# A ring of 21 weight units in all eight expert turns, and turns of 64 and 96 slots in another order

### Which function is being tuned?

```python
def moe_swiglu(h, router_w, router_b, w_gate, w_up, w_down):    # h: (1, 256, 1024)
    ht = h.reshape(Bn * S, D)
    logits = (ht @ router_w).astype(jnp.float32) + router_b.astype(jnp.float32)
    top_val, top_idx = lax.top_k(logits, TOP_K)                 # TOP_K = 2
    gates = jax.nn.softmax(top_val, axis=-1)
    combine = jnp.sum(jax.nn.one_hot(top_idx, N_EXPERTS, dtype=jnp.float32) * gates[..., None], axis=1)
    out = jnp.zeros_like(ht)
    for e in range(N_EXPERTS):                                  # 8 experts
        out = out + combine[:, e:e + 1] * swiglu(ht, w_gate[e], w_up[e], w_down[e])
    return out.reshape(Bn, S, D)
# w_gate, w_up: (8, 1024, 3584), w_down: (8, 3584, 1024); swiglu = (silu(h @ w_gate) * (h @ w_up)) @ w_down
```

### Which lines change?

The ring of the expert turns has 21 places. Fourteen are the old ring; the seven others (`late`) lie in the memory of `whi`, `wlo`, `xhi`, `xlo`, `hhi` and `hlo`, and their first loads wait for the last split product of the dense parts (`half_done` at `2 * MOE`). The further turns of 128 slots, which need the split tiles, keep 14 places. The order of the turns becomes half, three, half, three, half, three, three, half. Two semaphores of the gathers are merged into one.

```diff
-KINDS = ("half", "three", "three", "half", "three", "three", "half", "half")
+KINDS = ("half", "three", "half", "three", "half", "three", "three", "half")
+LATE = 7
...
+        def slot(self, u):
+            return u % (RING if self.further is not None else RING + LATE)
...
         def loads(self, u):
-            return 16 * ((MOE + u) // RING + 1) + self.turn * LOADS_PER
+            s = self.slot(u)
+            earlier = (MOE + s) // RING if s < RING else 0
+            if self.further is not None:
+                return 16 * (earlier + NE * ROUNDS + u // RING + 1) + self.further * LOADS_PER
+            return 16 * (earlier + self.turn * ROUNDS + u // (RING + LATE) + 1)
...
         ring = sb("ring", [P, RING, UNIT])
-        whi = sb("whi", [P, SPLITS, HALF], F32R)
-        wlo = sb("wlo", [P, SPLITS, HALF], F32R)
+        with ExitStack() as lent:
+            def lend(name, shape):
+                return lent.enter_context(nc.sbuf_tensor(name, shape, F32R))
+
+            whi = lend("whi", [P, SPLITS, HALF])
+            wlo = lend("wlo", [P, SPLITS, HALF])
+            xhi = lend("xhi", [P, DT, T])
+            xlo = lend("xlo", [P, DT, T])
+            hhi = lend("hhi", [P, 2, 512])
+            hlo = lend("hlo", [P, 2, 512])
+        late = sb("late", [P, LATE, UNIT])
...
+        def unit_rows(u, p):
+            if p is None:
+                return ring[:, u % RING, :]
+            s = p.slot(u - MOE)
+            return ring[:, (MOE + s) % RING, :] if s < RING else late[:, s - RING, :]
...
+        def unit_loaded(u, p):
+            s = p.slot(u)
+            return loaded[(MOE + s) % RING] if s < RING else late_loaded[s - RING]
...
-                    holder, n_ = (p, j - RING + 1) if j >= RING else (prev, j - RING + 1 + PER)
-                    if holder is None or holder.kind == "full":
-                        sp.wait_ge(lo_ready, 2 * (MOE + j - RING + 1) if holder is None else holder.halves(2 * n_))
+                    slots = RING if p.further is not None else RING + LATE
+                    if prev is None and j < RING:
+                        sp.wait_ge(lo_ready, 2 * (MOE + j - RING + 1))
+                    elif prev is None and j < slots:
+                        sp.wait_ge(half_done, 2 * MOE)
                     else:
-                        sp.wait_ge(half_read if holder.kind == "half" else three_read, holder.reads(n_))
-                    sp.dma_start(view(MOE + j, k), src).then_inc(loaded[(MOE + j) % RING], 16)
+                        if j >= slots:
+                            holder, n_ = p, j - slots + 1
+                        elif p.further is not None and prev.further is None:
+                            holder, n_ = prev, PER
+                        else:
+                            holder, n_ = prev, j - slots + 1 + PER
+                        if holder.kind == "full":
+                            sp.wait_ge(lo_ready, holder.halves(2 * n_))
+                        else:
+                            sp.wait_ge(half_read if holder.kind == "half" else three_read, holder.reads(n_))
+                    sp.dma_start(view(MOE + j, k, p), src).then_inc(unit_loaded(j, p), 16)
...
-                    mm.then_inc(three_gathered, 1)
+                    mm.then_inc(columns_gathered, 1)
...
-                    pe.wait_ge(loaded[(MOE + u) % RING], p.loads(u))
+                    pe.wait_ge(unit_loaded(u, p), p.loads(u))
```

More of the change, by code:

```diff
@@ L113, in build_trunk @@
     HALVES = 2 * PER
-    assert PER % RING == 0
+    assert PER % RING == 0 and PER % (RING + LATE) == 0
+    ROUNDS = PER // (RING + LATE)
     def wide_units(sc):
@@ L126, in build_trunk, with __init__ @@
     class Place:
-        def __init__(self, kind, turn, earlier, column):
-            self.kind, self.turn, self.column = kind, turn, column
+        def __init__(self, kind, turn, earlier, column, further=None):
+            self.kind, self.turn, self.column, self.further = kind, turn, column, further
             self.full, self.three, self.half = (earlier[k] for k in SLOTS)
+        def slot(self, u):
+            return u % (RING if self.further is not None else RING + LATE)
         def loads(self, u):
-            return 16 * ((MOE + u) // RING + 1) + self.turn * LOADS_PER
+            s = self.slot(u)
[3 more added lines that the diff above has]
+            return 16 * (earlier + self.turn * ROUNDS + u // (RING + LATE) + 1)
         def halves(self, n_):
@@ L154, in second @@
     def second(j):
-        return Place("full", NE + j, {**PLACED, "full": PLACED["full"] + j}, NE + j)
+        return Place("full", NE + j, {**PLACED, "full": PLACED["full"] + j}, NE + j, further=j)
     with ExitStack() as ctx:
@@ L335, in build_trunk @@
         loaded = [sem(f"loaded{s}") for s in range(RING)]
+        late_loaded = [sem(f"late_loaded{s}") for s in range(LATE)]
         hi_ready = sem("hi_ready")
@@ L434, in build_trunk @@
         half_turned = sem("half_turned")
-        first_gathered = sem("first_gathered")
         first_x = sem("first_x")
@@ L443, in build_trunk @@
         three_read = sem("three_read")
-        three_gathered = sem("three_gathered")
+        columns_gathered = sem("columns_gathered")
         three_x = sem("three_x")
@@ L486, in build_trunk, with view @@
         VECTORS, SMALL = 16 * (len(rows) + 1), 16 * (8 + FR // NH)
-        def view(u, k):
-            return ring[:, u % RING, :].rearrange("p (k n) -> p k n", k=k)
+        def unit_rows(u, p):
[3 more added lines that the diff above has]
+            return ring[:, (MOE + s) % RING, :] if s < RING else late[:, s - RING, :]
+        def view(u, k, p=None):
+            return unit_rows(u, p).rearrange("p (k n) -> p k n", k=k)
+        def unit_loaded(u, p):
+            s = p.slot(u)
+            return loaded[(MOE + s) % RING] if s < RING else late_loaded[s - RING]
         def half_shape(u):
@@ L495, in half_shape, with raw_half @@
             return (DT, P) if k == DT else (k // 2, UNIT // k)
-        def raw_half(u, h):
+        def raw_half(u, h, p=None):
             k, n_ = half_shape(u)
@@ L500, in raw_half @@
                 return view(u, DT)[:, :, h * P:(h + 1) * P]
-            return ring[:, u % RING, h * HALF:(h + 1) * HALF].rearrange("p (k n) -> p k n", k=k)
+            return unit_rows(u, p)[:, h * HALF:(h + 1) * HALF].rearrange("p (k n) -> p k n", k=k)
         def split_half(part, u, h):
@@ L544, in split_hi @@
             u, h = x // 2, x % 2
-            if h == 0:
-                eng.wait_ge(loaded[u % RING], 16 * (u // RING + 1) if p is None else p.loads(u - MOE))
+            if h == 0 and p is None:
+                eng.wait_ge(loaded[u % RING], 16 * (u // RING + 1))
+            elif h == 0:
+                eng.wait_ge(unit_loaded(u - MOE, p), p.loads(u - MOE))
             if x >= SPLITS:
                 eng.wait_ge(half_done, x - SPLITS + 1 if p is None else p.halves(x - 2 * MOE - SPLITS + 1))
-            eng.activation(split_half(whi, u, h), raw_half(u, h), ACT.Copy).then_inc(hi_ready, 1)
+            eng.activation(split_half(whi, u, h), raw_half(u, h, p), ACT.Copy).then_inc(hi_ready, 1)
         def split_lo(eng, x, p=None):
@@ L554, in split_lo @@
             eng.wait_ge(hi_ready, x + 1 if p is None else p.halves(x - 2 * MOE + 1))
-            eng.tensor_tensor(split_half(wlo, u, h), raw_half(u, h), split_half(whi, u, h).bitcast(F32),
+            eng.tensor_tensor(split_half(wlo, u, h), raw_half(u, h, p), split_half(whi, u, h).bitcast(F32),
                               ALU.subtract).then_inc(lo_ready, 1)
@@ L937, in gathered_columns @@
                 for h in range(2):
-                    s.wait_ge(three_gathered, 2 * p.three + h + 1)
+                    s.wait_ge(columns_gathered, 2 + 2 * p.three + h + 1)
                     s.activation(xt[:, 4 * h:4 * h + 4, :].rearrange("p k n -> p (k n)"),
@@ L945, in _ @@
             for h in range(2):
-                s.wait_ge(first_gathered, h + 1)
+                s.wait_ge(columns_gathered, h + 1)
                 s.activation(xs[:, :, 64 * h:64 * h + 64], bank[(7, 3)[h]][:, 0:256].rearrange("p (j n) -> p j n", n=64),
@@ L1400, in _ @@
                                        disp[:, t, 0:64], start=(t == 0), stop=(t == TT - 1))
-                mm.then_inc(first_gathered, 1)
+                mm.then_inc(columns_gathered, 1)
             def full_wide(p, at, sc, b, middle=None, taken=False):
@@ L1433, in half_wide @@
                             mm = pe.matmul(bank[b][64 * h:64 * h + 64, 0:w], xs[:, kk % 4, 64 * (kk // 4):64 * (kk // 4) + 64],
-                                           view(MOE + u, k)[:, r, w * h:w * h + w], start=(kk == 0), stop=(kk == DT - 1))
+                                           view(MOE + u, k, p)[:, r, w * h:w * h + w], start=(kk == 0), stop=(kk == DT - 1))
                     mm.then_inc(half_read, 1)
@@ L1465, in product @@
                             mm = pe.matmul(bank[b + part][m * q:m * q + m, 0:c], lhs,
```

(6 more changed lines are left out.)

### What did one profiled run look like?

How to read it: one execution, slowest core, us unless ns; L and a number is a source line. 1 busy time by engine, 2 the same in 40 slices (tenths; PEclk the granted TensorE clock), 3 DMA queues, 4 the chain that set the end, 5 groups by cost and what they waited for, 6 DMA issues and landing times.

```text
span 1287.7 us, 21501 instructions
## 1 busy us (share of the span) xinstructions
PE 1243.2 (97%) x9533; PEld 726.2 (56%) x9533; DVE 325.7 (25%) x545; ACT 265.2 (21%) x449; POOL 39.9 (3%) x72
## 2 busy tenths in 40 slices
PE   8999999998999999999999999999999999998877
PEld 8879999988888534344544533444453444342222
DVE  5976545566575300100010010010001000101000
ACT  6555444445434200000000000000000001000001
POOL 6400000000000000000000000000000000000000
PEclk9999999999999999999999999999999999999999
DMA  8398565563425499999999999999999999999996
GB/s 277 131 300 292 192 197 177 184 196 116 147 71 176 186 413 406 409 413 408 408 408 384 385 387 414 407 409 413 406 410 413 385 391 377 413 410 408 413 407 269
DMA packets 137612, 418.71 MB, mean 325 GB/s; under 512 B 9200, under 2 KB 48808, under 8 KB 125224
## 3 DMA queue, kind: packets, MB, share of 16 engines
q1 hardware_dynamic: 137288, 416.72, 84.5%
q10 hardware_dynamic: 224, 0.54, 0.1%
HBM read 416.19 MB, written 1.05 MB: 324 GB/s over the span
## 4 chain that ended last, share of the span: by engine, by line
PE 76%; DMA 13%; DVE 5%; SPq 3%; ACT 2%; issue 1%; DVEq 0%; ACTq 0%
PE bank L1465 22%; PE bank L1635 11%; PE bank L1433 10%; PE bank L1070 7%; PE bank L1071 7%; PE bank L1072 7%; DMA ring<-in_moe_w_gate 6%; DMA ring<-in_moe_w_down 5%; PE bank L1565 3%; SPq L627 2%; DMA ring<-in_moe_w_up 1%; DVE arena L527 1%; DVE wlo L555 1%; PE bank L1387 1%; PE bank L1613 1%
## 5 line engine op out<-in xcount | busy, mean ns | idle before, releaser
L1465 PE MATMUL bank<-ring,arena 128*32 128x256 f32 (+3 forms) x3072 | 301.4, 416 | 1.6 <-DMA ring<-in_moe_w_gate 1.5
L1465 PEld LDWEIGHTS bank<-ring,arena 128*32 128x32 f32 (+1 forms) x3072 | 132.6, 119 | 160.1 <-issue 113.7
L1433 PE MATMUL bank<-ring,arena 128*64 128x512 f32 (+1 forms) x1024 | 202.1, 543 | 11.9 <-DMA ring<-in_moe_w_gate 8.0
L1070 PE MATMUL bank<-xhi,whi 128*128 128x256 f32 x608 | 174.1, 286 | 4.9 <-DVE wlo L555 2.3
L1071 PE MATMUL bank<-xlo,whi 128*128 128x256 f32 x608 | 172.0, 283 | 0.0
L1072 PE MATMUL bank<-xhi,wlo 128*128 128x256 f32 x608 | 171.9, 283 | 0.0
L555 DVE TENSOR_TENSOR wlo<-ring,whi 128x1024 fp32r<-128x1024 f32 x118 | 147.8, 1262 | 91.2 <-ACT whi L549 91.0
L1635 PE MATMUL bank<-ring,arena 128*32 128x256 f32 (+1 forms) x1344 | 149.8, 451 | 0.0
L1433 PEld LDWEIGHTS bank<-ring,arena 128*64 128x64 f32 x1024 | 70.2, 137 | 135.3 <-issue 95.6
L549 ACT ACTIVATE whi<-ring 128x1024 fp32r<-128x1024 f32 x118 | 123.8, 1058 | 76.4 <-PE bank L1072 68.6
L1070 PEld LDWEIGHTS bank<-xhi,whi 128*128 128x128 f32 x608 | 116.4, 191 | 7.0 <-DVE wlo L555 3.2
(11 more groups left out here) (266 smaller groups left out, 886.5 us busy)
## 6 DMA issues: line engine op xcount, KB each, us to landing
ring<-in_moe_w_gate SPq DMA_DIRECT2D x112, 1024.0 KB, 18.2
ring<-in_moe_w_up SPq DMA_DIRECT2D x112, 1024.0 KB, 15.7
ring<-in_moe_w_down SPq DMA_DIRECT2D x112, 1024.0 KB, 15.9
ring<-in_od_w_in SPq DMA_DIRECT2D x12, 1024.0 KB, 5.3
ring<-in_ffn_w_gate SPq DMA_DIRECT2D x11, 1024.0 KB, 8.0
ring<-in_ffn_w_up SPq DMA_DIRECT2D x11, 1024.0 KB, 6.5
ring<-in_ffn_w_down SPq DMA_DIRECT2D x11, 1024.0 KB, 5.0
ring<-in_ev_w_in SPq DMA_DIRECT2D x6, 1024.0 KB, 9.3
```

The source lines that it names most:

```text
L1070: pe.matmul(dst, lhs[0], rhs[0], start=start, stop=False)
L1433: mm = pe.matmul(bank[b][64 * h:64 * h + 64, 0:w], xs[:, kk % 4, 64 * (kk // 4):64 * (kk // 4) + 64], view(MOE + u, k)[:, r, w * h:w * h + ...
L1465: mm = pe.matmul(bank[b + part][m * q:m * q + m, 0:c], lhs, view(MOE + u, k)[:, r, c * q:c * q + c], start=(kk == 0), stop=(kk == DT - 1))
```

### How long did it take before?

| | before |
|---|---|
| median of 3 runs | 1289.53 us (1288.42 to 1291.72) |
| profiled execution, time / span | 1289.76 us / 1287.7 us |
| TensorE busy | 1243.2 us (97% of the span) |
| VectorE / ScalarE busy | 325.7 / 265.2 us |
| granted TensorE clock, mean | 0.997 |
| DMA over the span | 418.71 MB, mean 325 GB/s |
| gathers of the eight turns begin at | 428.4, 506.7, 627.7, 751.0, 836.0, 956.8, 1080.0, 1166.3 us |
| last weight unit waited for lands at | 1275.8 us |

### What was predicted before the run?

Weight loads (1243 us plus 12 of tail: 1255) and TensorE (last gather 1163 us, then 85 and about 8: 1256) were taken to meet; 3 us of stalls and 2 from span to time gave 1261 us, between 1254 and 1273.

### Did it help?

The edit saved 1.5% of the run time.

| | before | after |
|---|---|---|
| median | 1289.47 us (1288.42 to 1291.72) | 1269.59 us (1268.44 to 1270.44) |
| ratio | | 0.9845, 95% interval 0.9832 to 0.9859 |
| span of the profiled execution | 1287.7 us | 1268.4 us |
| mean rate of DMA over the span | 325 GB/s | 330 GB/s |

A forecast was written before the change was run, and what follows sets the result against it.

The forecast's parts named there:

- early start of the loads: Before the first turn, 415 to 435 us: seven more units go out while DMA idles, moving 18 us of loading.
- The rate losses behind pairs of long turns: Second turn of each 96-slot pair: full ring cuts loads to 391 and 390 GB/s; at 409, 11 us saved.
- The order itself: Expert turns: alternation and seven more places keep the surplus mostly under the ring's size; no separate size given.
- 0 to 3 units ahead at their ends, I add 3 us of stalls: Short turns in the middle: the ring runs almost dry, 0 to 3 units ahead at their ends; 3 us added.
- the forecast's own turns: TensorE's turns from the first gather at 428.4 us: one of 78, two of 85, three of 121, one of 123 us.
- 1163 + 3: TensorE's last gather: forecast at 1163 us from the summed turns, with 3 us of stalls added.
- 85 and about 8 of tail: After the last gather at 1163 us: a turn of 85 us and about 8 of tail, so TensorE ends at 1256.
- The two limits: Kernel's end: loads from 419 us take 1243 for 322 units plus 12 of tail, 1255; TensorE 1256; the two meet.
- The rival: Weight loads: more queued and a second memory give 395 GB/s, not 409; 1288 us, no change; within 0.3% chance 0.04.

### Why was the prediction right, and where it was off?

All medians side by side, in us. "Places" are those of the ring of weight units; the old order of the turns has the long ones (96 slots) in two pairs, the new one lets short and long alternate in the middle:

| | old order | new order |
|---|---|---|
| 14 places | 1289.5 | 1288.0 |
| 21 places, loads into the seven new ones held until the first turn | 1279.9 (beside 1289.0 for the kernel before) | 1286.5 |
| 21 places | 1266.1 | 1269.6 (the change) |

**The main cause is the early start of the loads.** Seven units go out while TensorE does the router's work, in a stretch in which DMA had moved nothing for 20 us. The forecast gave this 18 us. With those seven loads held back, and all else as changed, the kernel took 1286.5 instead of 1269.6 us: 16.9 us of the 19.9. With the old order the same hold cost 12 to 14 us (1266.1 against 1279.9 us in the medians, 1264.1 against 1276.3 in the spans). This step held.

**The rate losses behind pairs of long turns.** The forecast was that the ring, full in the second turn of a pair, had cost 11 us, and that alternation and seven places give them back. The losses did go: the rate there was 391 and 390 GB/s, and in the changed kernel it is 402 or more from the first turn to 1247 us. But this bought 3 us (1289.5 to 1286.5), not 11. In the old order the seven places without the early start bring 1289.0 to 1279.9 us, which is 9 of the 11; in the new order only 1288.0 to 1286.5. The new order makes TensorE, not the loads, the limit of the last 345 us, and there a saved load has no worth.

**The order itself.** The forecast counted alternation as help. By itself it gave 1.5 us, and with the larger ring it costs 3.5 us (1266.1 us with the old order, 1269.6 with the new). It spends the units that are ahead on two short turns in the middle, and TensorE stands dry in the second of them.

**The step that failed: "0 to 3 units ahead at their ends, I add 3 us of stalls".** The fifth turn alone lost 11 us: 94.7 us against 83.6 us in a kernel whose loads were cut to half rows, so that TensorE never waits for one. By the forecast's own turns the fifth ends at 428.4 + 490 = 918.4 us, when 14 + (918.4 - 419) / 2.56 = 209 units have landed and 210 are wanted, so its count was one short there already. And these turns, of 78, 121 and 85 us, came from the kernel before, in which TensorE had itself waited for loads in places; undisturbed they are 76, 120 and 84 us. Five turns then take 482.5 us and not 490, which is 3 units of loading. Undisturbed, TensorE would reach the end of the fifth turn at 910.9 us, when 14 + (910.9 - 419) / 2.57 = 205 units have landed: by this estimate five short, 12 us, against 11 measured. The sum hid this miss, by luck: undisturbed, the turns up to the last gather are 8.7 us shorter than forecast, so that it came at 1167.0 us, and the forecast had it at 1163 + 3. (The sum behind 1163 comes to 1162.4.)

**The term that was mis-sized: the last turn, "85 and about 8 of tail".** It takes 101.4 us, the same with the loads cut, and this is nearly all of the 8.6 us between 1261 and 1269.6. Of it 87 us go by up to where a next gather would stand, 3.4 of them eight matmuls that put the residual into the last banks; from there to the end it is another 14.4 us.

**The two limits.** The forecast had loads and TensorE both end at 1255 to 1256 us. For TensorE that is what the kernel with cut loads shows, 1255.1, though again by luck: the turns that were too long in the sum and the last turn that was too short cancel. For the loads it was too early. The last one lands at 1251.1 us in the changed kernel, not at 1243, and with 12 us behind it that allows 1263. The old order with 21 places, where loads do set the end, shows the same: last landing at 1252.6 us, end at 1264.1. Part of this is that the rate does not hold up to the last landing; in the changed kernel's end it falls to less than half:

```profile
1245.00:1250.00 5.00, 5.00 (x36) 2.35 (x34) 0.42 (x1) 0.00 (x0) 0.00 (x0) 1.00 0.47 191
```

The changed kernel ends at 1268.4 because the two limits bind one after the other: the loads up to the end of the fifth turn at 923 us, TensorE from there on. The rival, that more queued loads and a second place to write to would lower the rate to 395 GB/s, did not come: it stayed at 408 to 410 in the turns up to 1167 us and at 402 in the last. On the ceiling, the Trainium skill, "Perfetto Trace Analysis", section "Roofline", says that a single active core may pull more than its share of 358 GB/s and is then bounded by its 16 DMA engines at about 435 GB/s; the trace agrees in that whole turns run at 410 GB/s, at a DMA share of 1.02, and none at more than 412.

### What carries over to other kernels?

When two streams of work have nearly equal lengths, the end is not the larger of the two sums: keep a ledger of units landed and units wanted at each boundary, with the consumer's durations from turns in which it did not wait. Of the two orders measured here, the one that put the slow consumers ahead of the fast ones was the better with the larger ring (1266.1 against 1269.6 us): stock is built before it is spent, and the shortage came in the last turn. Alternation looks balanced, and brought it forward to the fifth turn. Other orders were not run. And first look where the supplier is idle for want of room: moving loads into that hole was worth more here (16.9 us, and 12 to 14 in the old order) than all that the larger ring did afterwards (1.5 and 9 us).

### What did the runs show that was not expected?

Seven more places were worth 9.0 us in the old order of the turns and 1.5 us in the new one, with no early start in either. And a higher rate of DMA does not say who is at the limit: with 14 places and the order alone changed, the seventh turn loaded at 383 GB/s with no loss of time (TensorE was busy for 122.74 of its 123 us), as TensorE had waited for no load since 965 us.
